# Storing attention queries, gates and recurrence rows by residue mod 16, with the d=1 masks on VectorE

## The edit

Inside each supertile of 512 tokens, token 16 q + r is stored in place 32 r + q: queries and attention gates (ScalarE's evictions read PSUM with a stride of 16), and recurrence rows (GpSimd's product). Keys and values stay in token order. Queries of a d=16 or d=4 block are then runs of 32 elements, those of a d=1 block runs of 8; the same holds for what the value products write to PSUM. The rotary tables are made in both orders. x and the output are read and written in rows of the new order. The masks of "d1" and "p1" units move from GpSimd to VectorE, as a product with a bf16 mask. The other masks take patterns of 4 x 32 queries.

```diff
+    t = 16 * (q % 8) + q // 8
+    am = np.concatenate([(t >= k), (t <= k)], axis=1).astype(np.float32)
...
+    xr_v = x_d.rearrange("(n q j i) d -> n j i q d", q=32, j=4, i=4)
+    out_v = out_d.rearrange("(n q j i) d -> n j i q d", q=32, j=4, i=4)
...
-        tp = [Y1[n // 2][:, (n % 2) * 256:(n % 2) * 256 + 256] for n in range(7)]
-        tpi = Y1[0].bitcast(I32)[:, 0:256]
-        cosc, sinc = LNR[0][:, 0:256], LNR[1][:, 0:256]
+        tp = [Y1[0][:], Y1[1][:], Y1[2][:], Y1[3][:], E2[0][:], E2[1][:], E1[1][:, 0:256]]
+        tpi = Y1[0].bitcast(I32)[:]
+        cosc, sinc = LNR[0], LNR[1]
...
-                e.dma_start(out=cs_d[k].rearrange("f (g i) -> g f i", g=16), in_=t).then_inc(s_cso, 16)
+                e.dma_start(out=cs_d[k].rearrange("f (g i) -> g f i", g=16), in_=t[:, 0:256]).then_inc(s_cso, 16)
+                e.dma_start(out=csr_d[k].rearrange("f (g i) -> g f i", g=16), in_=t[:, 256:512]).then_inc(s_cso, 16)
...
-                for k, t in enumerate((COS, SIN)):
-                    e.dma_start(out=t, in_=bass.AP(cs_t, k * 8 * S + st * 512, [[0, 16], [S, 8], [1, 512]])).then_inc(s_cs, 16)
+                    e.wait_ge(s_cso, 64)
+                for k in range(2):
+                    for rows, of in ((slice(0, 64), csr_t), (slice(64, 128), cs_t)):
+                        e.dma_start(out=CS[rows, k, :], in_=bass.AP(of, k * 8 * S + st * 512, [[0, 8], [S, 8], [1, 512]])).then_inc(s_cs, 16)
...
-                e.activation(out=sgA[c][:], in_=t, func=AF.Silu).then_inc(s_sgA, 1)
+                e.activation(out=sgA[c][:].rearrange("p (r q) -> p r q", r=16), in_=t.rearrange("p (q r) -> p r q", r=16), func=AF.Silu).then_inc(s_sgA, 1)
...
-                e.activation(out=qst[c][:], in_=t, func=AF.Copy).then_inc(s_qst, 1)
+                e.activation(out=qst[c][:].rearrange("p (r q) -> p r q", r=16), in_=t.rearrange("p (q r) -> p r q", r=16), func=AF.Copy).then_inc(s_qst, 1)
...
-                e.tensor_tensor(out=yh[h][:], in0=Y1[h][:], in1=SG[:, h, :], op=ALU.mult).then_inc(s_yh, 1)
+                e.tensor_tensor(out=yh[h][:].rearrange("p (r q) -> p q r", r=16), in0=Y1[h][:].rearrange("p (q r) -> p q r", r=16), in1=SG[:, h, :].rearrange("p (q r) -> p q r", r=16), op=ALU.mult).then_inc(s_yh, 1)
...
-            s0 = r + d * 128 * j - b * HB
-            return slice(s0, s0 + d * (128 * nb - 1) + 1, d)
+            if d == 16:
+                first, dims = 2048 * j + 32 * r, [[512, 4], [1, 32]]
+            elif d == 4:
+                first, dims = 512 * j + 32 * r, [[512, nb], [128, 4], [1, 32]]
+            else:
+                first, dims = 512 * (j // 4) + 8 * (j % 4), [[8 if j % 4 < 3 else 488, nb], [32, 16], [1, 8]]
+            return first - b * HB, [x for x in dims if x[1] > 1]
+
+        def query_ap(t, half, first, dims):
+            return bass.AP(t, half * HB + first, [[HB, 64]] + dims)
+
+        def like(flat, dims):
+            if len(dims) == 1:
+                return flat
+            if len(dims) == 2:
+                return flat.rearrange("p (a b) -> p a b", a=dims[0][1])
+            return flat.rearrange("p (a b c) -> p a b c", a=dims[0][1], b=dims[1][1])
...
-                        ins = e.matmul(out=t[:, hh, col:col + w], lhsT=kTb[s % 2][hp, ks], rhs=qTb[s % 2][hp, qs], start=True, stop=True)
+                        ins = e.matmul(out=like(t[:, hh, col:col + w], qs[1]), lhsT=kTb[s % 2][hp, ks], rhs=query_ap(qTb[s % 2], hh * 64, *qs), start=True, stop=True)
...
+                    if dd == 16:
+                        first, dims = oc.start // 4, [[128, 4], [1, 32]]
+                    elif dd == 4:
+                        first, dims = oc.start // 4, [[128, 4], [1, 32]]
+                    else:
+                        first, dims = oc.start // 16, ([[8, 2]] if w == 256 else []) + [[32, 16], [1, 8]]
                     for hh in range(2):
-                        ins = e.matmul(out=pO[G % 2][:, hh, oc], lhsT=vb[:, hh * 64:hh * 64 + 128], rhs=prob(gp)[:, hh, col:col + w], start=g in opens and n_ == 0, stop=g in closes and n_ + 1 == len(todo), skip_group_check=True)
+                        out = bass.AP(pO[G % 2], hh * 512 + first, [[1024, 128]] + dims)
+                        ins = e.matmul(out=out, lhsT=vb[:, hh * 64:hh * 64 + 128], rhs=like(prob(gp)[:, hh, col:col + w], dims), start=g in opens and n_ == 0, stop=g in closes and n_ + 1 == len(todo), skip_group_check=True)
...
+            e.wait_ge(s_AM, 16)
+            for hh in range(2):
+                for k in range(2):
+                    ins = e.tensor_copy(out=msk1[:, hh, 2 * k:2 * k + 2, :], in_=AM[:].rearrange("p (s q) -> p s q", s=2))
+            ins.then_inc(s_msk1, 1)
+            e.wait_ge(s_msk1, 1)
+
+            def mask(g):
+                e.wait_ge(s_exp, g + 1)
+                m = msk1[:].rearrange("p h s q -> p h (s q)")
+                if units[g][1] == "p1":
+                    t, m = prob(g)[:], m[:, :, 128:256]
+                else:
+                    t, m = cols_of(prob(g)[:], g), cols_of(m, g)
+                    if t.shape[2] == 512:
+                        t, m = t.rearrange("p h q -> p (h q)"), m.rearrange("p h q -> p (h q)")
+                e.tensor_tensor(out=t, in0=t, in1=m, op=ALU.mult).then_inc(s_mskD, 1)
...
-                    r0 = 4 * (G % 8)
-                    dst = acc[:].rearrange("p h (i r) -> p h r i", r=16)[:, :, r0:r0 + 4, :]
-                    e.tensor_copy(out=dst, in_=pO[G % 2][:].rearrange("p h (r i) -> p h r i", r=4)).then_inc(s_ev, 1)
+                    dst = acc[:].rearrange("p h (n a i) -> p h n a i", n=4, a=4)[:, :, :, G % 8, :]
+                    e.tensor_copy(out=dst, in_=pO[G % 2][:].rearrange("p h (n i) -> p h n i", n=4)).then_inc(s_ev, 1)
...
+                if step < NU and units[step][1] in ("d1", "p1"):
+                    mask(step)
...
-                    t = prob(g)[:].rearrange("p h (r q) -> p (h r) q", r=4)
-                    ins = e.affine_select(out=t, in_=t, pattern=[[0, 8], [-1, 128]], compare_op=ALU.is_ge, fill=0.0, base=0, channel_multiplier=1)
-                elif kind == "p1":
-                    t = prob(g)[:]
-                    ins = e.affine_select(out=t, in_=t, pattern=[[0, 2], [-1, 128]], compare_op=ALU.is_ge, fill=0.0, base=0, channel_multiplier=1)
+                    t = prob(g)[:].rearrange("p h (r a q) -> p (h r) a q", r=4, a=4)
+                    ins = e.affine_select(out=t, in_=t, pattern=[[0, 8], [-1, 4], [-4, 32]], compare_op=ALU.is_ge, fill=0.0, base=0, channel_multiplier=1)
                 else:
-                    t = prob(g)[:].rearrange("p h (k s q) -> p h k s q", k=2, s=2)
-                    nafter = sum(x[3] == 256 for x in bl)
-                    same, after = t[:, :, :, 0, :], t[:, :, 0:nafter, 1, :]
-                    ins = e.affine_select(out=same, in_=same, pattern=[[0, 2], [0, 2], [1, 128]], compare_op=ALU.is_ge, fill=0.0, base=0, channel_multiplier=-1)
-                    if nafter:
-                        ins = e.affine_select(out=after, in_=after, pattern=[[0, 2], [0, nafter], [-1, 128]], compare_op=ALU.is_ge, fill=0.0, base=0, channel_multiplier=1)
+
+                    t = prob(g)[:].rearrange("p h (k s a q) -> p (h k) s a q", k=2, s=2, a=4)
+                    same, after = t[:, :, 0], t[:, :, 1]
+                    ins = e.affine_select(out=same, in_=same, pattern=[[0, 4], [1, 4], [4, 32]], compare_op=ALU.is_ge, fill=0.0, base=0, channel_multiplier=-1)
+                    if bl[-1][3] == 256:
+                        ins = e.affine_select(out=after, in_=after, pattern=[[0, 4], [-1, 4], [-4, 32]], compare_op=ALU.is_ge, fill=0.0, base=0, channel_multiplier=1)
...
+                if units[step][1] in ("d1", "p1"):
+                    continue
...
-                e.dma_start(out=out_v[n // 4][:, n % 4, :], in_=zt[n % NZ][:]).then_inc(s_out[n % NZ], 16)
+                e.dma_start(out=out_v[n // 4][n % 4], in_=zt[n % NZ][:]).then_inc(s_out[n % NZ], 16)
...
```

More of the change, by code:

```diff
@@ L61, in _const_table @@
     c[:, C_TRI:C_TRI + 128] = (k <= q).astype(np.float32)
-    am = np.concatenate([(q <= k), (q >= k)], axis=1).astype(np.float32)
+    t = 16 * (q % 8) + q // 8
+    am = np.concatenate([(t >= k), (t <= k)], axis=1).astype(np.float32)
     c[:, C_AMASK:C_AMASK + 256] = am
@@ L74, in build @@
     x_d = nc.dram_tensor("x", [S, D], F32, kind="ExternalInput").ap()
-    pos_d = nc.dram_tensor("pos", [128, S // 16], I32, kind="ExternalInput").ap()
+    pos_d = nc.dram_tensor("pos", [128, S // 8], I32, kind="ExternalInput").ap()
     win_d = nc.dram_tensor("w_in", [D, 4096], F32, kind="ExternalInput").ap()
@@ L87, in build @@
     cs_d = cs_t.ap()
+    csr_t = nc.dram_tensor("csr_scr", [2, 8, S], F32, kind="Internal")
+    csr_d = csr_t.ap()
     x_v = x_d.rearrange("(n j p) d -> n p j d", j=4, p=128)
-    out_v = out_d.rearrange("(n j p) d -> n p j d", j=4, p=128)
+    xr_v = x_d.rearrange("(n q j i) d -> n j i q d", q=32, j=4, i=4)
```

(43 more changed lines are left out.)

## The program it belongs to

```python
DILATED_PATTERNS = ((128, 1), (512, 4), (2048, 16))
hn = _rmsnorm(x, mix_norm_w[layer]); proj = hn @ w_in[layer]
aq, ak, av, ag, hq, hf, hi, hg = jnp.split(proj, split_at, axis=-1)
aq = _partial_rotary(aq, positions); ak = _partial_rotary(ak, positions)
# per pattern: on each of `dilation` residue sub-sequences, 128-query blocks
scores = jnp.einsum('bhrnqe,bhrnke->bhrnqk', qb, kw) * (e ** -0.5)
dist = ATTN_BLOCK + qi - kj
band = (dist >= 0) & (dist <= span)
...
num = sum(wts[i][..., None] * outs[i][0] for i in range(len(outs)))
den = sum(wts[i] * outs[i][2] for i in range(len(outs)))
...
y_attn = _head_rmsnorm(attn, attn_out_norm_w[layer], ATTN_HEADS) * jax.nn.silu(ag)
y_hgrn = _head_rmsnorm(rec, hgrn_out_norm_w[layer], HGRN_HEADS) * jax.nn.silu(hg)
x = x + jnp.concatenate([y_attn, y_hgrn], axis=-1) @ w_out[layer]
return _rmsnorm(x, final_norm_w)
```

## The kernel as it stood

| | |
|---|---|
| median of 3 runs | 1001.07 us (996.82 to 1022.33) |
| the profiled execution: its time, and span of the slowest core | 1002.98 us, 1001.4 us |
| busy, share of the span: TensorE, ScalarE, VectorE, GpSimd | 89%, 61%, 56%, 49% |
| chain that ended last, by engine | PE 59%, DMA 10%, issue 10%, DVE 9%, ACT 9% |
| 700 to 720 us (attention): busy us of TensorE, ScalarE, VectorE, GpSimd | 16.26, 15.57, 13.13, 15.46 |
| 780 to 800 us (attention): the same | 19.03, 17.67, 8.66, 17.73 |
| 880 to 1001 us (last stage): TensorE busy us; share of DMA | 103.68; 0.83 |

### Its profile

How to read it: one execution, slowest core, us unless ns; L and a number is a source line. 1 busy time by engine, 2 the same in 40 slices (tenths; PEclk the granted TensorE clock), 3 DMA queues, 4 the chain that set the end, 5 groups by cost and what they waited for, 6 DMA issues and landing times.

```text
span 1001.4 us, 20386 instructions; the slowest of 8 cores (986.8 to 1001.4 us)
## 1 busy us (share of the span) xinstructions
PE 887.6 (89%) x5792; PEld 470.2 (47%) x5792; DVE 565.5 (56%) x816; ACT 611.7 (61%) x966; POOL 493.2 (49%) x606
## 2 busy tenths in 40 slices
PE   2599999999999999899998789788889989999896
PEld 1244445454454454454543436445555655644342
DVE  4177376565554755665625406676567467576576
ACT  3266466555564574565554458779788888744343
POOL 5124455346146354462451558878888988600000
PEclk9799999999999999999998988999899999999999
DMA  9993415115125033152123435766885480559997
GB/s 180 176 206 106 138 60 163 44 61 151 42 70 158 32 109 104 43 174 37 65 78 97 125 87 128 174 141 132 180 222 136 109 210 18 184 158 310 302 291 284
DMA packets 126443, 137.33 MB, mean 137 GB/s; under 512 B 67072, under 2 KB 108544, under 8 KB 125824
## 3 DMA queue, kind: packets, MB, share of 16 engines
q1 hardware_dynamic: 106240, 107.45, 37.0%
q0 software_dynamic: 10112, 12.58, 8.2%
q10 hardware_dynamic: 9984, 15.99, 6.1%
HBM read 104.28 MB, written 42.21 MB: 146 GB/s over the span
## 4 chain that ended last, share of the span: by engine, by line
PE 59%; DMA 10%; issue 10%; DVE 9%; ACT 9%; ACTq 1%; POOL 1%; SPq 1%; DVEq 0%; POOLq 0%
PE pp L458 29%; PE pO L1429 10%; PE psc L1405 8%; PE pp L456 5%; DMA zt<-x 4%; ACT P L1459 4%; DVE CUM L879 2%; DMA yhl<-yh_scr 2%; DVE zt L1627 1%; PE ptr L468 1%; DVE zt L1636 1%; DMA W_F<-w_in 1%; DMA Y<-pos 1%; DVE Mt L887 1%; DMA v_scr<-vst 1%
## 5 line engine op out<-in xcount | busy, mean ns | idle before, releaser
L1459 ACT ACTIVATE P<-psc 128x1024 bf16<-128x1024 f32 (+2 forms) x128 | 114.9, 955 | 30.0 <-PE psc L1405 29.2
L1405 PE MATMUL psc<-qTb,kTb 64*128 64x128 bf16 (+1 forms) x936 | 110.1, 364 | 15.9 <-ACT P L1459 10.1
L1034 POOL TENSOR_TENSOR qdec<-QS,E 128x512 bf16<-128x512 f32 x32 | 42.3, 1320 | 153.7 <-ACT E L701 119.8
L1429 PE MATMUL pO<-P,V 128*128 128x128 bf16 (+1 forms) x752 | 102.2, 305 | 12.5 <-POOL P L1565 10.0
L1563 POOL TENSOR_SCALAR_AFFINE_SELECT P<-P 128x512 bf16<-128x512 bf16 x128 | 89.6, 703 | 27.2 <-ACT P L1459 27.1
L1026 POOL TENSOR_SCALAR stB<-stS,gt 128x128 bf16<-128x128 f32 x96 | 56.3, 602 | 79.7 <-DVE stS L933 79.5
L1429 PEld LDWEIGHTS pO<-P,V 128*128 128x128 bf16 x752 | 75.6, 126 | 38.0 <-issue 35.6
L1505 DVE TENSOR_TENSOR accF<-pO,acc 128x1024 f32<-128x1024 f32 x32 | 39.2, 1225 | 78.6 <-PE pO L1429 78.6
L1042 POOL TENSOR_TENSOR yh<-Y,SG 128x512 bf16<-128x512 f32 x32 | 50.2, 1599 | 63.1 <-ACT SG L634 63.1
L871 DVE CAST Vt<-pp 128x512 bf16<-128x512 f32 x32 | 21.3, 686 | 103.1 <-PE pp L456 102.9
L1405 PEld LDWEIGHTS psc<-qTb,kTb 64*128 64x128 bf16 x936 | 50.9, 124 | 56.7 <-issue 38.3
(11 more groups left out here) (150 smaller groups left out, 1838.6 us busy)
## 6 DMA issues: line engine op xcount, KB each, us to landing
zt<-x SPq DMA_DIRECT2D x32, 512.0 KB, 9.0
out<-zt SPq DMA_DIRECT2D x32, 512.0 KB, 5.7
xt<-x ACTq DMA_DIRECT2D x24, 512.0 KB, 5.4
V<-v_scr SPq DMA_DIRECT2D x14, 768.0 KB, 8.7
v_scr<-vst SPq DMA_DIRECT2D x32, 192.0 KB, 2.0
qk_scr<-qst SPq DMA_DIRECT2D x32, 128.0 KB, 1.8
qk_scr<-kst SPq DMA_DIRECT2D x32, 128.0 KB, 2.0
yh_scr<-yh SPq DMA_DIRECT2D x32, 128.0 KB, 4.1
```

The source lines that it names most:

```text
L1405: ins = e.matmul(out=t[:, hh, col:col + w], lhsT=kTb[s % 2][hp, ks], rhs=qTb[s % 2][hp, qs], start=True, stop=True)
L1429: ins = e.matmul(out=pO[G % 2][:, hh, oc], lhsT=vb[:, hh * 64:hh * 64 + 128], rhs=prob(gp)[:, hh, col:col + w], start=g in opens and n_ == ...
L1459: e.activation(out=cols_of(prob(g)[:], g), in_=cols_of(psc[ring_of_unit[g] % 2][:], g), func=AF.Exp, scale=0.125).then_inc(s_exp, 1)
```

## Measured

Slower: a run takes 18.9% more time than it did.

| | before | after |
|---|---|---|
| median of 4 runs | 1011.7 us (996.82 to 1030.94) | 1188.7 us (1183.66 to 1234.62) |
| ratio to before, 95% interval | | 1.189 (1.182 to 1.197), slower |
| span of the slowest core in the profile | 1001.4 us | 1188.9 us |
| first stage, to the first score | 593.4 us | 600.8 us |
| attention, to the first output product | 278.2 us | 253.4 us |

Two of the four runs before (1022.33 and 1030.94 us) and one after (1234.62 us) fell in a slower state of the chip, and the ratio leaves them out.

What follows compares the result with a forecast made beforehand. TensorE was taken as attention's first limit, with ScalarE close behind capping the gain. The sum was 1001 - 24 (exponentials' wait) + 3 (rotary tables) = 980 us, range 964 to 1003.

Steps and rivals of the forecast that it cites:

- the last stage's gathered rows keep their 4 KB: Last stage: loads of x and stores of the output keep 4 KB rows; no time was put in the sum.
- The way to be slower that was named: Attention: 8-element runs cost like single strides, d=1 loses about 45 us, VectorE's masks late; about 1015 us; slower by over 2%: 0.11.
- 60 to 70 us less TensorE work: Attention stage: score and value products that moved with an element stride become runs of 32, saving 60 to 70 us on TensorE.
- 24 us show as time: Attention stage: of the 30 us ScalarE's exponentials stood idle, 24 come back as time; ScalarE caps the gain.
- Sixteen d=4 value products: Attention, TensorE: 1.92 us scattered into PSUM against 1.06 for d=16; 0.86 us saved per pair, 32 pairs, 27 us.
- Sixteen d=16 scores: Attention, TensorE: 2.12 us before; 0.5 to 1 us saved per pair of units, 24 pairs, 12 to 25 us.
- Four d=4 scores: Attention, TensorE: 0.62 us before; about 0.31 us saved per score unit, 64 units, 20 us.
- The d=1 band: Attention stage: d=1 products, now in runs of 8, were expected to stay near their old speed.
- VectorE's masks: Attention stage: VectorE gains 64 products of 1024 elements, at most 78 us by its 1225 ns addition, into a queue that idles long.
- 90 us of masks: Attention stage: GpSimd loses the d=1 masks, two of 703 ns for each of 64 units, 90 us.
- The first stage: Start: rotary tables twice as wide, nine VectorE operations and two sines each about 0.3 us longer, some 3 us lost.

## Afterwards

### Why the prediction was wrong

The prediction was 980 us, a little faster. The kernel took 1188.7 us, 1.189 times the time before (1.182 to 1.197).

**The main cause: in the last stage the loads of x and the stores of the output ran on four of the 16 DMA engines.** The change wrote their DRAM access pattern as 4 neighbouring rows by 32 steps of 64 KB by 1024 elements. The last stage went from 130 to 335 us, with the DMA share at 0.30 and 118 GB/s where it had been 0.90 and 298 GB/s. With that pattern alone put into the kernel before, it took 1203.6 us. With 4 in front of runs of 32 neighbouring rows it took 1204.9 us; with one dimension of 128 rows, each 64 KB from the next, 998.0 us; so it is the dimension in front that costs and not the distance. (These kernels, like the one at 979.1 us below, add the products to rows of other tokens; only their times are used.) With 8 in front the rate was 210 GB/s at a share of 0.56. Divided by share times 16, the rates of 298, 118 and 210 GB/s are 21, 25 and 23 GB/s for each busy engine: an engine works as before, and their number follows the first dimension. The trace names no single engine, but it times every packet: from 900 to 960 us exactly four packets were under way for 81% of the time and never fewer, with 8 in front exactly eight for 67%, and before most often sixteen; a packet of 4 KB took 159 ns in all three. Since four were always under way, the long issues of SyncE (4 to 5 us) did not leave those four idle. The Trainium skill states the rule in "DMA: Bandwidth & Descriptors", section "Why a DMA increments its semaphore by 16 and not by 1": the number of engines is the largest, up to 16, that divides the slowest dimension of both access patterns, the ones of size 1 left out. By that rule 4 beside 128 partitions gives four engines and 8 gives eight; the traces agree.

**The step that failed** is the sentence that the last stage's gathered rows keep their 4 KB and so cost nothing. The rows did keep their 4 KB; what was left out is how the transfer is divided. The last stage before was already at a DMA share of 0.83 (0.90 and 298 GB/s from 900 to 960 us), so it had no room for a loss of engines. The sentence put the transfers at nothing, and they cost 205 us. The way to be slower that was named, short runs on TensorE and late masks on VectorE, was to cost TensorE 45 us; it came to some 7 us of scores and 4.1 us of waits for masks. The range, 964 to 1003 us, had no room for a second way.

**The attention stage** gained what was forecast, in part by luck. Predicted: 60 to 70 us less TensorE work, of which 24 us show as time, because ScalarE is close behind. The page's score and value groups fell from 110.1 to 75.3 us and from 102.2 to 75.9 us, together 61 us. The stage took 253.4 instead of 278.2 us, 25 us less, and ScalarE was then busy for 225.4 us of it, against 229.3 of 278.2 us before, which fits a cap by ScalarE. The luck is in where the 24 us came from. Of the 30.0 us that the exponentials of the d=4 and d=1 units waited, 16.6 came back and not 24; another 8.9 us were the wait of the d=16 exponentials, which the sum had not counted and which went altogether. Together that is 25.5 us.

The single terms moved too. Sixteen d=4 value products took 1.05 us instead of 1.92, as expected. Sixteen d=16 scores took 0.94 us (two of 0.47) instead of 2.12, 1.18 us less and not 0.5 to 1, although the weights are still read with a stride. Four d=4 scores took 0.41 us instead of 0.62, 0.21 us less and not 0.31. The 0.31 had come from half of the 0.61 us of eight d=1 scores; four of them issued alone took 0.39 us before the change:

```profile
811.09 0.39 PE L1405 MATMUL psc<-qTb,kTb 64*128 64x256 bf16 x4
```

The Trainium skill, "SBUF — State Buffer", section "Door 1: The DMA port swizzle (why `[64,N]` ≈ `[32,N]`)", says that any PSUM pattern that is not contiguous slows matmuls significantly. The trace agrees for the step of 16 bytes with which the d=4 values were written (1.92 against 1.06 us, 1.8 times) and not for runs: with runs of 32 they took 1.05 us, and d=1 values in runs of 8 took 0.50 us for four, as in order. Here the measurement decides.

**The d=1 band** was expected to stay near its old speed. Its values did (0.50 us for four products, both before and after); its scores took up to 0.84 us for eight instead of 0.61, at most some 7 us over 32 pairs of units (32 times 0.23), which did not keep the stage from gaining its 25 us.

**VectorE's masks** took 811 ns, under the 1225 ns that bounded them, and VectorE also won on its copy out of PSUM, 1220 ns instead of 1892, which the sum had left out. Its wait before the addition fell from 78.6 to 4.3 us; 49.5 us of masks and 18.9 us of waits for their exponentials took its place. GpSimd was to lose 90 us of masks; its two groups fell from 165.4 to 106.1 us, as one mask went from 703 to 952 ns, in a queue with 46 us of waits.

**The first stage** was to lose 3 us at the start. In the mean of the eight cores the second projection starts 2.7 us later (48.8 against 46.1 us), and the first score 5.3 us later (595.0 against 589.7). The other 2.6 us build up in between; GpSimd's product for the recurrence rows takes 3019 ns instead of 1599 now that its output has a step of 64 bytes, and VectorE's normalisation 1966 instead of 1549 ns. Which of them delays the stage, if either, was not tried.

With neighbouring rows in the last stage and all else of the change, the kernel took 979.1 us, ratio 0.977 (0.973 to 0.980): 1001 - 25 + 5 = 981 by the two traces, where the prediction had 1001 - 24 + 3 = 980. With its own rows kept and each transfer cut into four of 32 partitions it took 993.2 us, ratio 0.993 (0.991 to 0.996). That is the only version of the change here that computes the layer and is faster, by 0.7%. So the size of the gain of the rest was forecast, with errors that cancelled, and transfers without a price in the sum buried it.

### What to carry to other kernels

When a change touches a transfer, write down both access patterns with their dimensions, the slowest first, and not only the bytes of a row; a first dimension of 4 cost 205 us here, in a stage that had used all 16 engines, and the compute change earned 25. In the profile the sign is a chain that ends in transfers while the DMA share sits flat near a simple fraction (0.26 to 0.30 and 0.56 here) and the rate with it. If the order of rows is needed, write it with a large dimension in front where it has one (128 rows, each 64 KB from the next, ran at 306 GB/s), or cut the transfer by hand and count the issues (four parts ran at 271 GB/s).

### What the runs showed that was not expected

- A gather of 128 rows of 4 KB, 64 KB apart, runs at 306 GB/s with a DMA share of 0.95, as fast as 128 neighbouring rows (298 GB/s at 0.90).
- TensorE's scores read bf16 queries with a step of 8 bytes at 0.62 us for four products of 256 columns, and runs of 32 at 0.41 us, both with the clock granted at 1.00.
- GpSimd's product of 128x512 elements took 3.0 us in the mean with a step of 64 bytes in its bf16 output, against 1.6 us in order. ScalarE's copy of the queries took 589 ns with a step of 64 bytes in what it reads from PSUM and 590 ns without.
- With transfers on four engines SyncE was also held at its issues: the 64 of the last stage took 4.4 us in the median and up to 10.0 us, against 0.37 and 1.44 us before. With eight engines the median was 0.62 us.
- Four d=1 scores issued alone took 0.39 us and eight together 0.61 us, so half of a group of eight is not the time of four.
